# Two hybrid mixer blocks on one core: matmuls without a reader at three places of TensorE's queue

## The chip, the cores and the metric

The kernel runs on one core of a Trainium2 chip. The metric is the device time of one execution in microseconds (us), less is better. TensorE (PE) does the matmuls and the transposes, VectorE (DVE) and ScalarE (ACT) the elementwise work, SyncE (SP) only issues the transfers. Each engine works through its own queue in the order in which the program was written; semaphores are the only thing that ties the queues together.

## The reference

One sequence of 256 tokens, width 1024, fp32. First two layers of a block with four mixers side by side and a convolved feed-forward, then two layers of another kind. Cut to what the change touches (one of the first two layers):

```
h = rms_norm(x, mix_norm_g[l])
proj = einsum("bsd,dc->bsc", h, w_in[l])
o_moba = moba_mixer(...)            # softmax attention
o_mla  = mla_mixer(...)             # latent attention, then softmax
o_sb   = stick_breaking_mixer(...)  # z = q k^T; exp(log_sigmoid(z) - sum of later softplus) @ v
o_ssm  = mamba2_mixer(...)          # causal conv, (C B^T) * exp(decays) @ x, gated norm
heads = rms_norm(stack([o_moba, o_mla, o_sb]), head_out_g[l])
x = x + einsum("bsc,cd->bsd", concat([heads, o_ssm]), w_out[l])
h = rms_norm(x, ffn_norm_g[l])
x = x + einsum("bsf,fd->bsd", silu(gate) * up, ffn_w_out[l])
```

The sum of the later softplus in `o_sb` is a matmul with a triangular matrix. The second layers (sparse attention, retention, window attention, pooling) are not touched.

## The kernel before

`DEPTH` is 2, so there are two first mixers (`mixer1(0)` and `mixer1(1)`), each followed by a feed-forward `ffn`, then four more feed-forwards with an `even` and an `odd` mixer between them. The feed-forwards are dense matmuls.

In a first mixer every engine runs two generators, lane A (`moba_and_sticks`: softmax attention, then stick breaking) and lane B (`mla_and_ssm`: latent attention, then the state space mixer). `together` takes one step of lane A, one of lane B, and so on; a bare `yield` or `others(n)` leaves turns to the other lane. So the order of each queue is fixed when the program is built, and an instruction that waits holds up everything behind it on its engine, also the other lane's.

Lane A uses PSUM banks 0 to 3, lane B banks 4 to 7. `places[SEQ]` numbers half banks of 256 columns.

The stick-breaking part goes over two key tiles, `kt` = 1 (keys 128 to 255) and then `kt` = 0. For each: TensorE computes four heads' scores (L715); VectorE (L1553, L1554) and ScalarE (L1127, L1128) make a softplus of them; VectorE finishes it (L1558, L1559) and signals `sb_sp`; TensorE multiplies it with the triangular matrix into banks 2 and 3 (L723, for `kt` = 0 also L725); VectorE subtracts (L1564), ScalarE takes the exponential (L1131), VectorE masks (L1570) and signals `sb_a`, for which the next L715 or the product with the values (L645) waits.

The end of the state space part in lane B: TensorE spreads the running sums (L785) and multiplies C with B (L791); VectorE makes the arguments of the decays (L1624) and signals `ssm_arg`; ScalarE takes the exponential (L1169, L1170); VectorE multiplies (L1633) and signals `ssm_m`; TensorE multiplies with the values (L645). Between them stands lane A's norm matmul (L624). Behind that L645 come `out_ahead` and `project_out` (L534), the output projection, with one more L624 inside.

A record in the profile is one pass over the columns; every fp32 matmul of this kernel leaves two records, so "x24" are 12 matmuls. (The instruction order further down counts matmuls.)

Of the kernel before, what the change touches and what calls it, by code (L numbers as in the profile page):

```python
# [35 lines left out]
SEQ = 256  # L36
# [43 lines left out]
def others(n=1):  # L80

    for _ in range(n):
        yield
# [147 lines left out]
def build_program(nc, wmix, wfi, wfo, wmla, params, consts, masks, xin, positions, out):  # L231
# [8 lines left out]
    with ExitStack() as ctx:  # L240
        def sb(name, shape, dt=F32):
            return ctx.enter_context(nc.sbuf_tensor(name, shape, dt))

        PS = ctx.enter_context(nc.psum_tensor("PS", [P, 8, 512], F32))
# [3 lines left out]
        con = sb("con", [P, CC["end"]])  # L248
# [75 lines left out]
        S = Signals(*[ctx.enter_context(nc.semaphore(n)) for n in SIGNALS.split()])  # L324
# [7 lines left out]
        ident, ones, blk = C("ident", P), C("ones", P), C("blk", P)  # L332
# [185 lines left out]
        def _(pe):  # L518
            upto, take = counter(), chunk_counter()
# [129 lines left out]
            def softmax(a, fill=iter(())):  # L649
# [19 lines left out]
                if a.copy_to is not None:  # L669
                    yield  # L670
                    pe.wait_ge(S.pv_copied, upto(S.pv_copied))

            def moba_and_sticks(l, base, ahead):

                def both_v():

                    w = use(2, base, KD, 512)
                    for bank, (t0, tl) in zip((2, 3), TILES1):
                        for k in range(KD):
                            mm = pe.matmul(PS[:, bank, :], H[:, k, t0:t0 + tl], w[:, k, :], start=k == 0, stop=k == KD - 1)  # L680
                            if k == KD - 1 and bank == 3:
                                mm.then_inc(S.prod_done, 1)
                            if k % 4 == 3:
                                yield

                def sticks_qk():
                    w = use(3, base, KD, 512)
                    for i in range(4):
                        mm = tiles(w, [(P * i, P, 4 + i)], SEQ)
                        if i == 3:  # L690
                            mm.then_inc(S.prod_done, 1)
                        yield

                if l == 0:
                    take()
                    pe.wait_ge(S.w_first, 16)
                    w = wat(0, KD, 512)
                else:
                    w = use(0, base, KD, 512)
                from_gained(w, [(P * i, P, i) for i in range(4)], SEQ, 7).then_inc(S.prod_done, 1)  # L700
                normed_input()
                yield
                yield from norm_rope(moba_qk(l), both_v())
                pe.wait_ge(S.v_ready, upto(S.v_ready))
                yield from softmax(moba_soft(), sticks_qk())
                yield from norm_rope(head_norm(lane_a, l, 0))

                yield
                pe.wait_ge(S.qk_ready, upto(S.qk_ready))
                for kt in (1, 0):  # L710
                    R = SEQ - P * kt
                    if kt == 0:
                        pe.wait_ge(S.sb_a, upto(S.sb_a))
                    for i, h in enumerate(HEADS1):
                        mm = pe.matmul(places[SEQ][:, i, 0:R], half(2 + h // 2, h, SBQ)[:, P * kt:P * kt + P],  # L715
                                       half(h // 2, h, SBQ)[:, P * kt:SEQ], start=True, stop=True)
                    mm.then_inc(S.sb_z, 1)
                    yield from others(4)
                    pe.wait_ge(S.sb_sp, upto(S.sb_sp))
                    for j in range(2):  # L720
                        o = PS[:, 2 + j, 0:2 * R].rearrange("p (h t) -> p h t", h=2)
                        own = W2 if kt == 0 else QK[:, 4:8, :]
                        mm = pe.matmul(o, C("later", P), own[:, 2 * j:2 * j + 2, 0:R], start=True, stop=kt == 1)  # L723
                        if kt == 0:
                            mm = pe.matmul(o[:, :, P:SEQ], ones, QK[:, 4 + 2 * j:6 + 2 * j, 0:P], start=False, stop=True)  # L725
                    mm.then_inc(S.sb_tail, 1)
                    yield from others(4)
                pe.wait_ge(S.sb_a, upto(S.sb_a))
                values(lane_a, SEQ, TILES1, 4)
                yield  # L730
                yield from norm_rope(head_norm(lane_a, l, 2))
                yield from out_ahead(base, 6, ahead, SEQ, KD, PER1, 4, range(6))

            def mla_and_ssm(l, base):

                at, qk = lane_b1.at, lane_b1.QK

                def mla_v():
                    tokens(wm[:, 1152:1408].unsqueeze(1), 0, 256, TILES1, [(at // 2, 0), (at // 2, 256)],
                           src=CKV.unsqueeze(1), kt=1).then_inc(S.sub_done, 1)  # L740
                    yield

                def ssm_in(c, width, places_):

                    w = use(c, base, KD, width)
                    for i, place in enumerate(places_):
                        mm = tiles(w, [(P * i, P, at + place)], SEQ)
                        if i == len(places_) - 1:
                            mm.then_inc(S.prod_done, 1)
                        yield  # L750


                tiles(use(1, base, KD, 484), [(0, P, at), (P, P, at + 1), (2 * P, P, at + 2), (3 * P, 96, at + 4),
                                              (3 * P + 96, 4, at + 5)], SEQ).then_inc(S.prod_done, 1)
                yield
                yield from norm_rope(mla_c(l))
                pe.wait_ge(S.kr_ready, upto(S.kr_ready))
                pe.wait_ge((S.wm_in0, S.wm_in1)[l], 16)
                tiles(wm[:, 0:768].rearrange("p (k c) -> p k c", k=2), [(96 * h, 96, at + h) for h in range(4)], SEQ,
                      src=CQ, kt=2, rows=96)  # L760
                for h in range(4):
                    o = places[SEQ][0:96, at + 4 + h, :]
                    pe.matmul(o, wm[:, 768 + 96 * h:864 + 96 * h], CKV[:, 0:SEQ], start=True, stop=False)
                    mm = pe.matmul(o, ident[0:96, 0:96], KR[0:96, 0:SEQ], start=False, stop=True)
                mm.then_inc(S.sub_done, 1)
                yield
                yield from norm_rope(mla_qk(l, 0))
                yield from norm_rope(mla_qk(l, 1), mla_v())
                pe.wait_ge(S.vb_ready, upto(S.vb_ready))
                yield from softmax(mla_soft(), ssm_in(4, 512, SSM_Z + SSM_XBC[0:2]))  # L770
                yield from norm_rope(head_norm(lane_b1, l, 1), ssm_in(5, 256, SSM_XBC[2:4]))

                yield from others(4)
                pe.wait_ge(S.ssm_dt, upto(S.ssm_dt))
                pe.wait_ge(S.ssm_xc, upto(S.ssm_xc))
                for kt in range(2):
                    pe.transpose(PS[:, at // 2 + 1, 4 * kt:4 * kt + 4], dt_[:, P * kt:P * kt + P], ident[0:4, 0:4])
                    pe.transpose(PS[:, at // 2 + 1, 8 + 4 * kt:12 + 4 * kt], acum[:, P * kt:P * kt + P], ident[0:4, 0:4])
                    for n in range(2):
                        c0 = (2 * kt + n) * P  # L780
                        mm = pe.transpose(PS[:, at // 2, c0:c0 + P], qk[:, n, P * kt:P * kt + P], ident)
                mm.then_inc(S.ssm_tr, 1)
                yield from others(2)
                for h in range(4):
                    pe.matmul(places[SEQ][:, at + 4 + h, :], C("sel", 512, 4)[:, P * h:P * h + P], acum[:, 0:SEQ],  # L785
                              start=True, stop=True)
                pe.wait_ge(S.vb_ready, upto(S.vb_ready))
                for kt in range(2):
                    for g in range(2):
                        lo, c0 = HD * g, 256 * kt  # L790
                        mm = pe.matmul(PS[:, at // 2 + g, c0:c0 + SEQ - P * kt], qk[lo:lo + HD, 2, P * kt:P * kt + P],  # L791
                                       qk[lo:lo + HD, 3, P * kt:SEQ], start=True, stop=True)
                mm.then_inc(S.ssm_cb, 1)
                yield from others(4)
                pe.wait_ge(S.ssm_m, upto(S.ssm_m))
                values(lane_b1, SEQ, TILES1, 0, place=4)
                yield
                yield from norm_rope(ssm_out(l))
# [1236 lines left out]
```

## Time and profile before

| what | value |
|---|---|
| median of 3 runs | 2087.88 us (2087.84 to 2088.58) |
| the profiled execution's own time | 2087.75 us |
| its span, first to last instruction | 2086.0 us |
| TensorE busy | 1924.2 us, 92% of the span |
| VectorE busy | 1131.0 us, 54% |
| ScalarE busy | 717.0 us, 34% |
| mean granted TensorE clock | 0.948 of full speed |

The first mixers lie at about 20 to 212 us and 400 to 604 us of the span; what is told here of the one holds, with other clock steps, for the other. The granted clock of TensorE has two levels in this trace, 1.00 (2.4 GHz) and 0.50 (1.2 GHz).

### The profile page before, as it was taken

Reading aid. Unit: us, or ns where it says so; the run is one execution under the profiler, and the core shown is the slowest. Engines: PE = TensorE matmul, PEld = TensorE weight load, DVE = VectorE, ACT = ScalarE, POOL = GpSimd, SP = SyncE. Lnnn points to the kernel's source line nnn. Section 1 sums busy time; section 2 is a strip of 40 time slices with the busy share of each in tenths; the row PEclk is TensorE's granted clock in tenths of the full one; section 3 lists DMA queues with packets and bytes.
Section 4 is the critical chain, followed back from the end, with each engine's and each line's share of the span. In section 5 each row is a group of like instructions: output and inputs, shape, how many; then the busy total and the mean of one; then the engine's idle time right before and its main releaser. Section 6 shows DMA issues by size and latency. Waiting matters only on the chain.

```text
span 2086.0 us, 31244 instructions
## 1 busy us (share of the span) xinstructions
PE 1924.2 (92%) x12692; PEld 1726.6 (83%) x12692; DVE 1131.0 (54%) x1810; ACT 717.0 (34%) x908; POOL 0.2 (0%) x4
## 2 busy tenths in 40 slices
PE   7988899998689999999989888899999999689998
PEld 5666899967489999999845746799999999469998
DVE  3543787524558866765234122366657753536763
ACT  2332555213335544343001222233343331324432
POOL 0000000000000000000000000000000000000000
PEclk9988999999799999999999976899999999769999
DMA  6120455430125554454222210344544553105553
GB/s 246 64 81 21 165 184 212 176 121 28 74 100 182 186 198 159 166 200 180 96 85 113 81 61 1 132 172 180 187 158 180 172 191 139 46 29 193 181 196 127
DMA packets 36033, 284.97 MB, mean 137 GB/s; under 512 B 4720, under 2 KB 6896, under 8 KB 7920
## 3 DMA queue, kind: packets, MB, share of 16 engines
q1 hardware_dynamic: 35952, 283.82, 37.8%
q8 instruction: 60, 0.98, 0.2%
q14 instruction: 21, 0.17, 0.0%
HBM read 282.75 MB, written 1.05 MB: 136 GB/s over the span
## 4 chain that ended last, share of the span: by engine, by line
PE 84%; DVE 9%; ACT 5%; DMA 1%; issue 1%; ACTq 0%; DVEq 0%
PE PS L926 17%; PE PS L927 17%; PE PS L928 17%; PE PS L592 10%; PE PS L534 6%; PE PS L601 4%; PE PS L645 3%; PE PS L569 3%; DVE split L1383 2%; ACT split L1033 2%; PE PS L680 1%; PE PS L624 1%; PE PS L655 1%; PE PS L872 1%; ACT more L1091 1%
## 5 line engine op out<-in xcount | busy, mean ns | idle before, releaser
L926 PE MATMUL PS<-Hhi,split 128*128 128x256 f32 (+1 forms) x2112 | 603.1, 286 | 14.5 <-DVE Hlo L1376 7.0
L1383 DVE TENSOR_TENSOR split<-wa,split 128x2048 fp32r<-128x2048 f32 (+1 forms) x180 | 450.6, 2503 | 280.9 <-ACT split L1033 280.9
L927 PE MATMUL PS<-Hlo,split 128*128 128x256 f32 (+1 forms) x2112 | 602.5, 285 | 0.0
L928 PE MATMUL PS<-Hhi,split 128*128 128x256 f32 (+1 forms) x2112 | 600.5, 284 | 0.0
L1033 ACT CAST split<-wa 128x2048 fp32r<-128x2048 f32 (+1 forms) x180 | 373.3, 2074 | 158.4 <-PE PS L928 148.9
L926 PEld LDWEIGHTS PS<-Hhi,split 128*128 128x128 f32 x2112 | 400.2, 190 | 20.8 <-DVE split L1383 10.0
L928 PEld LDWEIGHTS PS<-Hhi,split 128*128 128x128 f32 x2112 | 399.4, 189 | 0.0
L927 PEld LDWEIGHTS PS<-Hlo,split 128*128 128x128 f32 x2112 | 399.2, 189 | 0.1
L926 PE MATMUL PS<-hidhi,split 128*128 128x256 f32 (+1 forms) x1056 | 300.8, 285 | 6.4 <-DVE hidlo L1854 3.5
L928 PE MATMUL PS<-hidhi,split 128*128 128x256 f32 (+1 forms) x1056 | 299.9, 284 | 0.0
L927 PE MATMUL PS<-hidlo,split 128*128 128x256 f32 (+1 forms) x1056 | 299.1, 283 | 0.0
L592 PE MATMUL PS<-H,wa 128*128 128x272 f32 (+3 forms) x976 | 227.7, 392 | 9.4 <-DVE more L1482 3.6
L592 PEld LDWEIGHTS PS<-H,wa 128*128 128x128 f32 (+2 forms) x976 | 182.7, 189 | 48.3 <-DVE more L1482 3.7
L926 PEld LDWEIGHTS PS<-hidhi,split 128*128 128x128 f32 x1056 | 198.5, 188 | 8.3 <-DVE hidlo L1854 4.3
L927 PEld LDWEIGHTS PS<-hidlo,split 128*128 128x128 f32 x1056 | 199.2, 189 | 0.0
L928 PEld LDWEIGHTS PS<-hidhi,split 128*128 128x128 f32 x1056 | 198.3, 188 | 0.0
L1277 ACT ACTIVATE W<-W 128x256 f32<-128x256 f32 (+1 forms) x132 | 56.1, 425 | 259.4 <-DVE W L1834 247.5
L534 PE MATMUL PS<-MIX,wa 128*128 128x256 f32 (+1 forms) x576 | 137.0, 401 | 7.2 <-DMA wa<-in_wmix 4.7
L534 PEld LDWEIGHTS PS<-MIX,wa 128*128 128x128 f32 x576 | 114.4, 200 | 28.0 <-DMA wa<-in_wmix 5.1
L1018 ACT ACTIVATE sq<-X 128x272 f32<-128x272 f32 (+1 forms) x72 | 29.9, 425 | 246.3 <-DVE X L1401 246.3
L1844 DVE SCALAR_TENSOR_TENSOR W<-PS,par,W 128x254 f32<-128x254 f32 (+1 forms) x176 | 76.9, 478 | 23.7 <-ACT W L1270 16.3
L1401 DVE SCALAR_TENSOR_TENSOR X<-PS,X 128x256 f32<-128x256 f32 (+1 forms) x80 | 33.4, 426 | 93.1 <-PE PS L534 56.5
(219 smaller groups left out, 1577.5 us busy)
## 6 DMA issues: line engine op xcount, KB each, us to landing
wa<-in_wfi SPq DMA_DIRECT2D x132, 1024.0 KB, 4.8
wa<-in_wfo SPq DMA_DIRECT2D x48, 1408.0 KB, 6.0
wa<-in_wmix SPq DMA_DIRECT2D x23, 2048.0 KB, 7.6
wa<-in_wmix SPq DMA_DIRECT2D x8, 1024.0 KB, 4.9
wa<-in_wmix SPq DMA_DIRECT2D x5, 1536.0 KB, 6.5
wa<-in_wmix SPq DMA_DIRECT2D x2, 1936.0 KB, 11.4
wm<-in_wmla SPq DMA_DIRECT2D x2, 704.0 KB, 10.9
con<-in_consts SPq DMA_DIRECT2D x1, 1026.0 KB, 11.3
```

Source lines behind the costliest of these rows:

```text
L534: mm = pe.matmul(PS[:, m, 0:T], w[:, k, P * j:P * j + P], MIX[:, k, m0:m0 + T], start=first and k == ks[0], stop=last and k == ks[-1])
L569: mm = pe.matmul(places[T][0:m, place, 0:T], w[:, k, c0:c0 + m], HP[:, k, 0:T], start=k == 0, stop=k == KD - 1)
L592: mm = pe.matmul(places[T][0:m, place, 0:T], w[0:rows, k, c0:c0 + m], src[0:rows, k, 0:T], start=k == 0, stop=k == kt - 1)
L601: mm = pe.matmul(PS[0:tl, bank, at:at + n], src[:, k, t0:t0 + tl], w[:, k, c0:c0 + n], start=k == 0, stop=k == kt - 1)
L645: mm = pe.matmul(places[T][:, lane.at + place + pair, t0:T], lane.VP[0:tl, kt, head0 + h, :], lane.PT[0:tl, kt, HEADS1[h] if T == SEQ else ...
L926: pe.matmul(o, hi, xhi, start=first, stop=False)
L927: pe.matmul(o, hi, xlo, start=False, stop=False)
L928: return pe.matmul(o, lo, xhi, start=False, stop=last)
L1033: act.copy(whi[n % 2][:, 0:width], wa[:, slot, 0:width]).then_inc(S.w_hi, 1)
L1277: act.activation(W2[:, r % 2, 0:T], W1[:, 2 * (r % 2), 0:T], ACT.Silu).then_inc(S.silu_done, 1)
L1383: dve.tensor_tensor(out=wlo[n % 2][:, 0:width], in0=wa[:, c % 2, 0:width], in1=whi[n % 2][:, 0:width].bitcast(F32), op=ALU.subtract).then_ ...
L1844: ins = dve.scalar_tensor_tensor(out=w, in0=PS[:, 2 * r + j, 0:T - s], scalar=tap, in1=w, op0=ALU.mult, op1=ALU.add)
```

## The change

A new helper `keep_busy(bank, n)` issues n matmuls of the 128x128 matrix of ones with 256 columns of the table of constants, into the first 256 columns of a PSUM bank; nobody reads the result. It is called at three places of each first mixer: with n = 9 for `kt` = 1 and n = 4 for `kt` = 0 ahead of the wait on `sb_sp`, into bank 2, and with n = 8 into bank 7 ahead of the wait on `ssm_m`; there a wait on `ssm_arg` is put ahead of the new matmuls, since bank 7 is read until then.

```
+            def keep_busy(bank, n):
+
+                for _ in range(n):
+                    pe.matmul(PS[:, bank, 0:SEQ], ones, con[:, 0:SEQ], start=True, stop=True)
...
                     yield from others(4)
+                    keep_busy(2, 9 if kt else 4)
                     pe.wait_ge(S.sb_sp, upto(S.sb_sp))
...
                 yield from others(4)
+                pe.wait_ge(S.ssm_arg, upto(S.ssm_arg))
+                keep_busy(7, 8)
                 pe.wait_ge(S.ssm_m, upto(S.ssm_m))
                 values(lane_b1, SEQ, TILES1, 0, place=4)
```

No other engine's queue changes. The lines behind the new ones shift in their numbers: L715 becomes L720, L723 L729, L725 L731, L785 L791.

**First place (A), TensorE, stick breaking with `kt` = 1.** The difference of the order; L662 are the transposes of lane B's softmax, L723 the triangular products, L645 the product with the values of lane B, L676 the new matmuls.

```order
 L592 MATMUL PS<-H,wa 128x256 x8
 L662 MATMUL PS<-con,more 128x128 [waits sm_p]
 L662 MATMUL PS<-con,more 128x128 x7
-L723 MATMUL PS<-QK,con 128x256 [waits sb_sp]
-L723 MATMUL PS<-QK,con 128x256
+L676 MATMUL PS<-con 128x256 x9
+L729 MATMUL PS<-QK,con 128x256 [waits sb_sp]
+L729 MATMUL PS<-QK,con 128x256
 L645 MATMUL PS<-more,VP 128x256 [waits sm_ptc]
```

The nine new matmuls stand behind the transposes, and so behind the wait on `sm_p`, and ahead of the triangular products.

**Second place (B), TensorE, stick breaking with `kt` = 0.** Before, from the scores of the four heads on:

```order
L715 MATMUL PS<-MIX 128x256 [waits sb_a]
L715 MATMUL PS<-MIX 128x256 x3
L723 MATMUL PS<-W,con 128x512 [waits sb_sp,nr_done]
L725 MATMUL PS<-QK,con 128x2x128
L723 MATMUL PS<-W,con 128x512
```

The same place of the changed kernel:

```order
L720 MATMUL PS<-MIX 128x256 [waits sb_a]
L720 MATMUL PS<-MIX 128x256 x3
L676 MATMUL PS<-con 128x256 [waits nr_done]
L676 MATMUL PS<-con 128x256 x3
L729 MATMUL PS<-W,con 128x512 [waits sb_sp]
```

Four new matmuls stand between the scores and the triangular products, and the wait on `nr_done` (lane B's head norm, L1451 of VectorE), which the triangular product had, now stands on the first of them.

**Third place (C), TensorE, the end of the state space part.** The difference of the order; L624 is lane A's norm matmul, L645 the product with the values.

```order
 L624 MATMUL PS<-W,con 128x256 [waits nr_sq]
 L624 MATMUL PS<-W,con 128x256
+L676 MATMUL PS<-con 128x256 [waits ssm_arg]
+L676 MATMUL PS<-con 128x256 x7
 L645 MATMUL PS<-more,VP 128x256 [waits ssm_m]
 L645 MATMUL PS<-more,VP 128x256
```

Eight new matmuls stand between the norm matmul and the product with the values; the first waits for `ssm_arg`, which VectorE signals one step ahead of `ssm_m`.

## Rows read from the trace of the kernel before

**Rows 1.** The page: busy time by engine, and granted TensorE clock in 40 slices.

```profile
PE 1924.2 (92%) x12692; PEld 1726.6 (83%) x12692; DVE 1131.0 (54%) x1810; ACT 717.0 (34%) x908; POOL 0.2 (0%) x4
...
PEclk9988999999799999999999976899999999769999
```

**Rows 2.** Windows over both first mixers: stretch, its length, busy by engine, clock, DMA.

```profile
116.00:211.00 95.00, 74.82 (x325) 61.01 (x323) 41.98 (x83) 29.36 (x50) 0.00 (x0) 0.84 0.16 56
508.00:602.00 94.00, 73.34 (x331) 59.44 (x329) 42.39 (x84) 29.37 (x50) 0.00 (x0) 0.87 0.15 56
```

**Rows 3.** Chain that ended last, first mixer: start us, us, what.

```profile
128.19 1.97 PE PS L662 x8
130.15 1.62 PE PS L723 x4
131.77 2.62 PE PS L645 x16
...
142.16 1.11 PE PS L715 x8
...
151.71 1.67 DVE more L1600 x4
...
161.99 4.68 PE PS L645 x16
...
169.48 2.70 DVE more L1624 x8
...
173.82 2.70 DVE more L1633 x8
...
188.50 22.46 PE PS L534 x104
```

**Rows 4.** Timeline of the first mixer, PE and DVE, idle before in brackets.

```profile
143.36 1.23 DVE L1553 TENSOR_SCALAR W<-PS 128x1024 f32<-128x1024 f32 x1 [9.34 <-PE PS L715]
...
145.76 0.87 DVE L1451 SCALAR_TENSOR_TENSOR MIX<-more,par 128x256 f32<-128x256 f32 x2
...
150.69 2.04 PE L723 MATMUL PS<-W,con 128*128 128x512 f32 x2 [7.46 <-DVE W L1559]
...
155.08 0.78 PE L725 MATMUL PS<-QK,con 128*128 128x256 f32 x2
158.45 0.20 PE L777 MATMUL PS<-con,G 4*128 4x4 f32 x1 [2.59 <-ACT more L1165]
...
169.36 1.13 PE L624 MATMUL PS<-W,con 128*128 128x256 f32 x4
176.56 5.49 PE L645 MATMUL PS<-more,VP 128*128 128x256 f32 x16 [6.07 <-DVE more L1633]
...
187.48 1.03 PE L624 MATMUL PS<-more,con 128*128 128x256 f32 x4
```

**Rows 5.** Timeline of the second mixer, PE.

```profile
522.68 1.13 PE L723 MATMUL PS<-QK,con 128*128 128x256 f32 x4 [0.23 <-DVE QK L1559]
...
568.88 4.33 PE L645 MATMUL PS<-more,VP 128*128 128x256 f32 x16 [6.07 <-DVE more L1633]
573.04 5.35 PE L534 MATMUL PS<-MIX,wa 128*128 128x256 f32 x24
578.23 1.03 PE L624 MATMUL PS<-more,con 128*128 128x256 f32 x4
```

**Rows 6.** Windows with the granted clock (third figure from the end), both mixers.

```profile
128.20:131.40 3.20, 3.20 (x12) 2.83 (x13) 1.82 (x3) 1.07 (x2) 0.00 (x0) 0.50 0.90 379
...
165.60:170.40 4.80, 4.80 (x27) 3.58 (x25) 0.92 (x3) 1.07 (x2) 0.00 (x0) 0.99 0.01 3
...
176.60:182.60 6.00, 6.00 (x18) 5.19 (x19) 1.14 (x4) 0.00 (x0) 0.00 (x0) 0.50 0.00 0
...
519.30:521.30 2.00, 0.00 (x0) 0.00 (x0) 1.40 (x3) 1.68 (x5) 0.00 (x0) 1.00 0.60 131
...
568.90:571.70 2.80, 2.80 (x9) 2.44 (x10) 0.72 (x2) 0.00 (x0) 0.00 (x0) 0.50 0.00 0
```

## Prediction

> **What bounds the kernel now.** I read the page first. TensorE is busy for 92% of the span and its granted clock is at or near full almost everywhere; the slices in which it sinks are the mixers [rows 1]. The windows over the last half of the two first mixers, the only code that the change touches, show a mean clock of 0.84 and 0.87 and a TensorE that is busy for 74.8 of 95.0 us and 73.3 of 94.0 us [rows 2]. So there are some 20 idle microseconds in each, and some time at half speed behind them.
>
> Next I read the chain that ended last through the first mixer, because an idle TensorE costs only where the chain runs through it, and an extra matmul costs only there too. From 128.19 us to 143.26 us the chain is TensorE alone, one matmul behind the other: the transposes L662, L723, L645, the projections of lane B, and L715 [rows 3, 4]. Then it leaves TensorE for VectorE (L1553 at 143.36 and on through L1600), touches TensorE for L645 at 161.99, goes through L1624, ScalarE and L1633, and comes back to TensorE at 176.56. From there on it stays with L645 and L534 to the end of the mixer [rows 3, 4].
>
> Last I looked at the three places in the timeline, with the order of the changed kernel beside it: is TensorE idle exactly where the new matmuls stand?
>
> **The price of one.** A new matmul is two records of 256 columns. The nearest form is L534, 128 rows and 256 columns: 104 records in 22.46 us at full clock, 0.216 us each [rows 3]. So nine cost 18 x 0.216 = 3.89 us, four 1.73 us, eight 3.46 us at full clock, and twice that at half. The cheapest 256-column record in the rows is L715 with 64 rows, 1.11 us for 8, 0.139 us [rows 3]; I take 0.216, since the new ones have all 128 rows, and keep 0.139 for the range.
> The Trainium skill (TensorE: Matmul & The Clock Gate, section Back-to-back issue gap) puts a matmul alone at its columns divided by 2.4 GHz plus 2.5 ns, by my estimate 0.109 us for 256 columns. By that price the sum below would be -1.0 us instead of +2.9 us. The trace's fp32 records of the same width do not agree, at 0.216 us each; the measurement decides.
>
> **Place A, nine matmuls, `kt` = 1.** The wait of TensorE there, ahead of L662, is for lane B's softmax, and the new matmuls stand behind L662 in the queue. What they stand ahead of, L723, waited for nothing in the first mixer (it follows L662 at 130.15) and for 0.23 us in the second [rows 3, 5]. So they fill no wait: they push back L723 and all that follows. Nothing behind takes the delay up: TensorE goes without a gap to L715, and VectorE stands idle for 9.34 us until L715 is done [rows 4]. In the first mixer the clock is at half for 128.2 to 131.4 us [rows 6]; some of the new matmuls run in that stretch, but they displace L723 and a bit of L645 from it, which then run at full clock. The delay is thus the full-clock price in either case: +3.89 us in the first mixer, 3.89 - 0.23 = +3.66 us in the second. Together +7.55 us.
>
> **Place B, four matmuls, `kt` = 0.** Here is a real wait: L723 stood idle for 7.46 us [rows 4]. The first new matmul waits for `nr_done`, signalled at 145.76 + 0.87 = 146.63 us, and four take 1.73 us at full or 3.46 us at half clock, so they end by 150.09 us, ahead of L723's 150.69. They cost nothing; the cover is what is left of that wait, 0.6 us at the worse clock. Without the cover up to 3.46 us of delay would first eat the slack behind. They also give nothing: L723 and L725 end at 155.86, and the next on TensorE, L777, waits until 158.45 for ScalarE [rows 4]; the chain runs through VectorE's L1560 and L1600 at that time [rows 3]. Faster triangular products are waited for by nobody. Zero.
>
> **Place C, eight matmuls, ahead of `ssm_m`.** TensorE ends L624 at 169.36 + 1.13 = 170.49 us. `ssm_arg` comes with the end of L1624 at 172.18 us, `ssm_m` with the end of L1633 at 176.52 us [rows 3, 4]. The new wait holds nothing but the new matmuls and L645, which waits for the later signal anyway. Eight take 3.46 us at full clock and end at 175.64, 0.9 us ahead of `ssm_m`: no cost. The gain: L645, and L534 behind it, found the clock at half until 182.6 us in the first mixer and 571.7 us in the second [rows 6]. From the start of L645 to the next L624 the trace has 187.48 - 176.56 = 10.92 us and 578.23 - 568.88 = 9.35 us [rows 4, 5]. At full clock the same work is 2.62 us for L645 (as at 131.77) plus 24 x 0.216 = 5.18 us for the 24 records of L534, 7.80 us [rows 3, 5]. If TensorE is kept going up to L645, the gain is 3.12 us and 1.55 us, and L534 behind runs without a gap to the end, so it is the chain's. Together -4.67 us.
> For this the clock must still be up when the new matmuls begin, after 170.49 to 172.18, 1.7 us of idleness. A gap of about 2.1 us left it at full in the second mixer (519.3 to 521.3) and at half in the first (the stretch from 128.2) [rows 6]; the shorter gap is more likely to be passed over than not.
>
> **Sum.** +7.55 + 0 - 4.67 = +2.88 us on the profiled execution's 2087.75 us, 2090.6 us. The median of the three runs lies 0.13 us above that execution, so I put the changed kernel's median at 2090.8 us, +0.14%. A measurement of this kernel tells a change from none at about 0.2%, 4.2 us; the forecast is inside that.
>
> **The rivals.**
> - *Half clock at C, slower.* If the clock falls in the 1.7 us ahead of the new matmuls in both mixers, they begin at half. The trace shows the clock rise some 6.1 us after L645's start in the first mixer and 2.9 us after it in the second [rows 4 to 6]. With half speed for t us, the eight take 3.46 + t/2, 4.9 to 6.5 us, against the 4.34 us between the two signals: L645 starts 0.6 to 2.2 us late, though at full clock. That adds 1.2 to 4.4 us over both mixers; with the middle, +5.7 us, 2093.6 us. It is a slowdown by more than 0.2% once L645 is late by more than 0.65 us in each. For it: the gap of the first mixer at 128 us. Against: the gap here is shorter, and in one mixer alone it is worth only +0.6 to +2.2 us.
> - *The new matmuls do not hold the clock, slower.* They multiply constants. Were they not to count as work, L645 would gain nothing and be late by 6.92 - 4.34 = 2.6 us in each mixer: 7.55 + 5.2 = +12.7 us, 2100.6 us. Against: the stretch 165.6 to 170.4, half of it matmuls of only four rows with a table of constants (L785), had a clock of 0.99 [rows 6].
> - *Cheap records.* At 0.139 us a record, place A costs 2.50 + 2.27 us, and the sum is +0.1 us, 2088.0 us. The price by the page of the Trainium skill above is of this kind. Against: no record of 128 rows and 256 columns is that cheap in the rows.
> - *The clock stays up from B to C.* Then L645 at 161.99 would also run at full clock, 2.62 instead of 4.68 us in each mixer: 2.88 - 4.1 = -1.2 us, 2086.7 us. Against: 3.4 us of idleness remain ahead of the matmuls at B, and nothing is put into the gap between L725 and L777.
> - *Place A is covered, faster.* If something else ended later than L715, A would cost nothing and C's gain stand alone: -4.67 us, 2083.2 us, -0.22%. It decides where VectorE has at least 3.9 us of other work ahead of L1553; it has an idle stretch of 9.34 us there instead [rows 4].
>
> **How the numbers follow.** The forecast, including a fall of the clock ahead of C in one mixer, has 0.64, half clock at C in both 0.17, matmuls that do not hold the clock 0.03, cheap records 0.06, a clock that stays up 0.05, a covered A 0.05. The forecast's own range is 2089.6 to 2092.6 us. The range of 8 in 10 reaches from just below the clock that stays up, 2086.5 us, to a little over the middle of the half-clock case, 2094.0 us; outside are the covered A, the matmuls that do not hold the clock and the worst of the half-clock case. Slower by over 0.2% are most of the half-clock case, the matmuls that do not hold the clock and the upper edge of the forecast: 0.25. Faster by over 0.2% is only the covered A: 0.05. The rest, 0.70, is within 0.2%.
>
> **What would show it.** In the changed kernel's timeline: 18 records of the new line directly behind L662 at about 130 us, no idle time ahead of the triangular product, and L715's successor some 3.9 us later than before, with VectorE's wait ahead of L1553 longer by as much. At B, the new records start with the end of L1451, and L777 still waits for ScalarE. At C, 16 records from `ssm_arg` on, a wait of under 1 us ahead of L645, and 7.8 us from L645 to the next L624 in both mixers at a clock of 1.00. The prediction is wrong if the triangular product at A still has a wait ahead of it, if the records come at well under 0.216 us, or if the windows behind C show 0.50.

## The result and the profile after

The changed kernel takes 2094.65 us (median), against 2087.65 us for the kernel before in the same comparison: +7.0 us, ratio 1.0037, 95% interval 1.0026 to 1.0049. That is slower by more than the 0.2% that a measurement can tell, and above the forecast range (2090.8 us, 2086.5 to 2094.0). One of its eight runs was disturbed (3007.9 us) and is left out of the ratio. The profiled execution took 2094.14 us, 6.39 us more than that of before.

The page shows a longer span and, all the same, a granted clock that is at or above that of [rows 1] in the first mixers (the first 12 slices):

```profile
span 2092.3 us, 31410 instructions
...
PEclk9999999999899999999999887899999999869999
```

First the places that the change touches, in the timeline of TensorE, first mixer (start us, us, engine, line, with the idle time before in brackets; one row is of VectorE). It answers to [rows 3, 4]:

```profile
128.54 1.09 PE L662 MATMUL PS<-con,more 128*128 128x128 f32 x8 [2.12 <-DVE more L1520]
129.47 4.05 PE L676 MATMUL PS<-con 128*128 128x256 f32 x18
133.35 1.03 PE L729 MATMUL PS<-QK,con 128*128 128x256 f32 x4
...
145.97 1.23 DVE L1561 TENSOR_SCALAR W<-PS 128x1024 f32<-128x1024 f32 x1 [9.34 <-PE PS L720]
...
149.30 3.78 PE L676 MATMUL PS<-con 128*128 128x256 f32 x8 [3.46 <-DVE MIX L1459]
153.21 2.05 PE L729 MATMUL PS<-W,con 128*128 128x512 f32 x2
...
161.06 0.19 PE L783 MATMUL PS<-con,G 4*128 4x4 f32 x1 [4.09 <-ACT more L1173]
...
172.21 1.13 PE L624 MATMUL PS<-W,con 128*128 128x256 f32 x4
175.07 5.41 PE L676 MATMUL PS<-con 128*128 128x256 f32 x16 [1.74 <-DVE more L1632]
180.32 2.78 PE L645 MATMUL PS<-more,VP 128*128 128x256 f32 x16
182.93 5.35 PE L534 MATMUL PS<-MIX,wa 128*128 128x256 f32 x24
188.12 1.03 PE L624 MATMUL PS<-more,con 128*128 128x256 f32 x4
```

The reader sees three things. At A the 18 records follow L662 without a gap and L729 follows them without a gap. The four at B end just as L729's operands come, and L783 still waits 4.09 us for ScalarE. At C the sixteen take 5.41 us, not 3.46, and L645 starts right behind them with no wait at all: it is late. But from the start of L645 to the next L624 it is 7.80 us, as worked out, where before it was 10.92.

The second mixer, answering to [rows 5]:

```profile
521.53 1.09 PE L662 MATMUL PS<-con,more 128*128 128x128 f32 x8 [2.12 <-DVE more L1520]
522.46 4.05 PE L676 MATMUL PS<-con 128*128 128x256 f32 x18
526.35 1.03 PE L729 MATMUL PS<-QK,con 128*128 128x256 f32 x4
...
567.83 5.41 PE L676 MATMUL PS<-con 128*128 128x256 f32 x16 [1.74 <-DVE more L1632]
573.08 2.78 PE L645 MATMUL PS<-more,VP 128*128 128x256 f32 x16
575.70 5.35 PE L534 MATMUL PS<-MIX,wa 128*128 128x256 f32 x24
580.88 1.03 PE L624 MATMUL PS<-more,con 128*128 128x256 f32 x4
```

Windows of the changed kernel (stretch, length, busy by engine, clock third from the end): C in the first mixer, what follows it, C in the second mixer, and three stretches of the even mixer, far behind anything that the change touches.

```profile
175.20:178.50 3.30, 3.30 (x9) 2.70 (x10) 1.84 (x6) 2.63 (x4) 0.00 (x0) 0.56 0.00 0
178.60:216.00 37.40, 33.69 (x158) 29.08 (x156) 13.73 (x30) 8.45 (x15) 0.00 (x0) 0.99 0.17 60
...
567.70:571.00 3.30, 3.17 (x8) 2.57 (x9) 1.66 (x6) 2.78 (x4) 0.00 (x0) 0.56 0.00 0
...
1159.60:1167.40 7.80, 7.80 (x25) 5.43 (x25) 1.74 (x4) 1.01 (x1) 0.00 (x0) 0.66 0.13 50
1167.40:1184.50 17.10, 17.10 (x65) 13.86 (x65) 0.00 (x0) 2.03 (x2) 0.00 (x0) 0.86 0.00 0
1192.00:1208.40 16.40, 16.39 (x64) 13.34 (x65) 1.73 (x4) 0.00 (x0) 0.00 (x0) 0.90 0.00 1
```

To see where the time went I took VectorE, whose 1810 instructions are the same in both kernels, and subtracted the start of each one in the trace of before from its start in the trace of the changed kernel:

| instruction of VectorE, start before | changed minus before |
|---|---|
| 143.36 us, L1553 of the first mixer, behind A | +2.61 us |
| 189.56 us, in the first output projection | +0.64 us |
| 497.64 us, early in the second mixer | +1.49 us |
| 539.16 us, behind A in the second mixer | +3.49 us |
| 586.28 us, second output projection | +2.65 us |
| 1095.03 us, even mixer | +2.84 us |
| 1220.14 us, even mixer | +9.33 us |
| 1291.30 us, even mixer | +7.79 us |
| 2080.46 us, the last | +6.36 us |

Each of these differences is between one execution and another, and they scatter without any edit. Five kernels of the experiments are the same as before up to an edit at about 575 us or later: at 189.56 us they stand at -2.02, -1.67, -1.07, -1.01 and +0.34 us. So in the mixers a difference of up to some 2 us in one trace need not come from the edit; the 6.5 us told next are well above that.

At 586 us, in the second output projection, the changed kernel is 2.65 us behind; the forecast for all was 2.88. The other 3.7 us come in the even mixer, whose instructions are untouched: 6.5 us are lost between 1095 and 1220 us, and some are regained behind. The timelines of TensorE show what was lost. Before:

```profile
1153.32 2.10 PE L624 MATMUL PS<-W,con 128*128 128x272 f32 x8 [1.33 <-ACT W L1064]
...
1156.75 5.45 PE L872 MATMUL PS<-more 80*128 80x272 f32 x24 [0.95 <-DVE more L1745]
1162.13 14.93 PE L592 MATMUL PS<-H,wa 128*128 128x272 f32 x64
...
1184.36 14.93 PE L592 MATMUL PS<-H,wa 128*128 128x272 f32 x64 [3.07 <-DVE MIX L1482]
```

Changed:

```profile
1156.16 2.10 PE L624 MATMUL PS<-W,con 128*128 128x272 f32 x8 [1.33 <-ACT W L1072]
...
1159.60 7.86 PE L880 MATMUL PS<-more 80*128 80x272 f32 x24 [0.95 <-DVE more L1753]
1167.39 17.33 PE L592 MATMUL PS<-H,wa 128*128 128x272 f32 x64
...
1192.01 16.62 PE L592 MATMUL PS<-H,wa 128*128 128x272 f32 x64 [3.06 <-DVE MIX L1490]
```

The gaps are the same to 0.01 us (1.33, 0.95 and some 3.07), but the three groups behind them take 2.41, 2.40 and 1.69 us longer, 6.5 us together, with a clock of 0.66, 0.86 and 0.90 in place of 1.00. The windows of before over the same groups:

```profile
1156.80:1162.10 5.30, 5.30 (x24) 3.85 (x24) 1.74 (x4) 0.97 (x1) 0.00 (x0) 1.00 0.16 68
1162.20:1177.00 14.80, 14.80 (x66) 12.29 (x66) 0.00 (x0) 2.03 (x2) 0.00 (x0) 1.00 0.00 1
1184.40:1199.10 14.70, 14.70 (x64) 12.18 (x65) 1.67 (x4) 0.00 (x0) 0.00 (x0) 1.00 0.00 0
```

I call this the dip.

The experiments ask two questions: what do A, B and C do in the mixers, and why is there a dip?

### The profile page after: what moved, and what is told of

Read it like the earlier page. It is cut to its first block, busy times and chain, and to the rows that moved or that the text cites. A ratio compares the mean times of both kernels' runs of the same rounds, so it can differ in the third digit from the quotient of the medians.

```text
span 2092.3 us, 31410 instructions
## 1 busy us (share of the span) xinstructions
PE 1943.9 (93%) x12776; PEld 1742.5 (83%) x12776; DVE 1131.4 (54%) x1810; ACT 717.0 (34%) x908; POOL 0.2 (0%) x4
## 3 DMA queue, kind: packets, MB, share of 16 engines
HBM read 282.75 MB, written 1.05 MB: 136 GB/s over the span
## 4 chain that ended last, share of the span: by engine, by line
PE 85%; DVE 9%; ACT 5%; DMA 1%; issue 1%; ACTq 0%; DVEq 0%
PE PS L934 17%; PE PS L935 17%; PE PS L936 17%; PE PS L592 10%; PE PS L534 6%; PE PS L601 4%; PE PS L645 3%; PE PS L569 3%; DVE split L1391 2%; ACT split L1041 2%; PE PS L685 1%; PE PS L624 1%; PE PS L676 1%; PE PS L880 1%; PE PS L655 1%
```

## The experiments

Theory 1 is the forecast's silent step: a delay or a saving in the mixers passes through everything behind as it is. Theory 2: where TensorE's clock falls in the later mixers depends on when they come, so equal instructions take different times. Ratios are to the kernel before, run beside each. "At 586", "at 1095" and "at 1220" below are the difference of the start of the same VectorE instruction from the trace of before, as in the table above; each comes from the one execution that was profiled, the median from all.

### One place at a time

Place A alone (`keep_busy` for `kt` = 0 and the lines ahead of `ssm_m` taken out):

```
-                    keep_busy(2, 9 if kt else 4)
+                    if kt:
+                        keep_busy(2, 9)
...
-                pe.wait_ge(S.ssm_arg, upto(S.ssm_arg))
-                keep_busy(7, 8)
```

> Only the nine matmuls at place A. Theory 1 (a delay is passed on as it is): 18 records of 0.216 us on the chain in each mixer, +7.5 us in all (2095.2 us), all of it in the two first mixers, and nothing changes behind them. Theory 2 (the granted clock in the later mixers depends on when they come): the two mixers add between 5 and 7.6 us, and the even mixer adds or takes off more than 1 us although its instructions are the same.

Measured: 2094.88 us, ratio 1.0035 (1.0023 to 1.0047), +7.2 us. At 586 +7.21 us, at 1220 +7.29, at the end +7.09: all of it in the two mixers, no dip. Theory 1 would do for this kernel. The price of A is as forecast (7.55).

Place C alone, as in the change (A and B taken out):

> Only the wait on ssm_arg and the eight matmuls at place C. Theory 1: the changed kernel showed the eight taking 5.41 us there and the product with the values starting 1.07 us late; so -3.1 + 1.1 us in the first mixer and -1.55 + 1.1 us in the second, -2.5 us in all (2085.2 us), nothing behind. Theory 2: the same -2.5 us at the end of the second mixer, but another total, off by more than 1 us either way. A rival of both: without A the gap ahead falls otherwise to the clock, the eight run at full speed, and the mixers give -4.7 us.

Measured: 2087.64 us, ratio 1.0001 (0.9992 to 1.0010). At 586 -2.62 us, at 1220 +4.05, at the end +1.00: the mixers gave the 2.6 us, and a dip took them back. The timeline at C is that of the changed kernel, with the same late start:

```profile
173.27 5.41 PE L676 MATMUL PS<-con 128*128 128x256 f32 x16 [1.74 <-DVE more L1631]
178.52 2.78 PE L645 MATMUL PS<-more,VP 128*128 128x256 f32 x16
```

Place B alone:

> Only the four matmuls at place B. All theories of the mixers: they stand in a wait of 7.46 us and end ahead of the triangular product, 0.0 us within 1 us at the end of the second mixer. Theory 1: total 0 (2087.7 us). Theory 2: total 0 too where the mixers end at the same time as before; if they end some tenths of a us otherwise, up to 1 us more.

Measured: 2090.51 us, ratio 1.0012 (1.0003 to 1.0021). At 586 +1.10 us, at 1220 +1.05, no dip. The profiled execution then lost 2.3 us more near its end (+3.39), in the last feed-forward. B does not gain, and +1.1 us at the end of the second mixer is just outside the 1 us that was expected: it came where the clock was at half in L662 of the second mixer (granted clock 0.62 from 521.5 to 526.0 us, L662 1.82 us where the changed kernel shows 1.09), not at B itself. Two kernels below that have no B show the same there (L662 1.84 us with the memsets, 1.75 us in the kernel before with 144 columns), so this is not put down to B.

Place C filled from its beginning, so that there is no idle time ahead of the new matmuls:

```
                 yield from others(4)
+                keep_busy(2, 13)
                 pe.wait_ge(S.ssm_m, upto(S.ssm_m))
```

> Only place C, filled from its beginning: thirteen matmuls into the free bank 2 right behind the norm matmul, without the wait on ssm_arg, 26 x 0.216 = 5.6 us in a gap of 6.07 us. The clock has no gap ahead of them in which to fall, so both theories give 7.8 us from the product with the values to the next norm matmul in both mixers, -4.7 us at the end of the second mixer. Theory 1: -4.7 us in all (2083 us). Theory 2: the later mixers add or take off more than 1 us to that; where they take the steps of the runs with a dip of the clock near 1160 us, +4 us, about -1 us in all.

Measured: 2092.33 us, ratio 1.0020 (1.0011 to 1.0030). In the first mixer the filling does what it should: 26 records in 5.78 us, L645 on time and at full clock. In the second mixer it does not: the same 26 records take 6.71 us, and L645 starts behind them without a wait, late.

```profile
169.32 5.78 PE L676 MATMUL PS<-con 128*128 128x256 f32 x26
175.55 2.88 PE L645 MATMUL PS<-more,VP 128*128 128x256 f32 x16 [0.46 <-DVE more L1639]
...
562.27 6.71 PE L676 MATMUL PS<-con 128*128 128x256 f32 x26
568.82 2.78 PE L645 MATMUL PS<-more,VP 128*128 128x256 f32 x16
```

In the first output projection (189.56 us) the kernel is 4.02 us ahead. But at 586 it is 1.61 us ahead, and at 1220 it is 5.98 us behind. So the expected -4.7 us at the end of the second mixer failed, in two places. In the second mixer the clock had fallen before the filling began (0.52 from 560.6 to 564.0 us), while TensorE had been working without a gap since 552.72 us; from there to 586 the kernel gained only 0.48 us. And 1.4 us were given back where the first feed-forward begins; its first product came sooner, at 213.2 us, but the clock was at half for longer behind it:

```profile
213.00:219.50 6.50, 6.29 (x30) 6.32 (x31) 5.31 (x9) 4.44 (x5) 0.00 (x0) 0.51 0.07 28
```

From 1095 us (-0.46) to 1220 us lies a dip. The ten executions fall into two groups of five, 2089.3 to 2091.1 and 2093.6 to 2095.4 us; the profiled one, with the dip, is of the upper. Whether those of the lower group had none was not seen.

Place A moved ahead of the wait of the transposes, where TensorE is idle for 2.12 us:

```
             def softmax(a, fill=iter(())):
...
                     yield from others_or(fill, 4)
+                    if a.T == SEQ and a.lane is lane_b1 and qt:
+                        keep_busy(2, 4)
                     pe.wait_ge(S.sm_p, upto(S.sm_p))
```

> Only place A, moved: four matmuls ahead of the wait of the transposes L662 (2.12 us of idleness) instead of nine behind them. They take 1.73 us at full clock and fit, so the delay of 3.9 us in each mixer is gone: 0 to -1.7 us at the end of the second mixer, the latter where the clock no longer falls ahead of the transposes as it did in the first mixer. Theory 1: 2086 to 2087.7 us. Theory 2: up to 6 us more with the dip.

```profile
125.82 1.89 PE L652 MATMUL PS<-con 128*128 128x256 f32 x8
128.10 1.09 PE L669 MATMUL PS<-con,more 128*128 128x128 f32 x8 [0.39 <-DVE more L1519]
129.43 1.13 PE L730 MATMUL PS<-QK,con 128*128 128x256 f32 x4 [0.23 <-DVE QK L1566]
```

In front of the wait, four cost nothing: 0.39 us of the wait are left. The transposes run at 1.09 us, but so they do in some kernels with no edit ahead of them. At 586 the kernel is 1.22 us ahead, no more than the scatter told above; at 1220 it is 5.34 us behind (a dip), and the median is 2090.73 us, ratio 1.0016 (1.0006 to 1.0025). Position and number were changed together: at 0.216 us a record four behind the wait would cost 1.73 us, and nine, 3.89 us, would not fit into 2.12 us ahead of it. So what is shown is that four ahead of the wait are covered; the total again hides that.

### Pure delays

Nothing of the change, but n matmuls without a reader at the start of the second first mixer's output projection, where TensorE is busy without a gap:

```
                 left = [k for k in range(kt) if k not in done]
+                if T == SEQ and per == PER1 and base:
+                    keep_busy(7, n)
```

With n = 3 and n = 6:

> The kernel before with three matmuls without a reader at the start of the second first mixer's output projection, 1.30 us. Theory 1: +1.3 us, 2089.0 us. Theory 2: less than that where the half-clock stretches behind take some of it up, or 4 us and more where the even mixer falls into the dip near 1160 us; not a straight line with the +10 us that six of them gave.

> None of the change; six matmuls without a reader at the start of the second first mixer's output projection, where TensorE is busy without a gap at full clock: a pure delay of 12 x 0.216 = 2.59 us for all that follows, about the 2.65 us by which the changed kernel ends its second mixer later. Theory 1: +2.6 us in all (2090.3 us). Theory 2: the even mixer adds 3 to 4 us more, as in the changed kernel, +6 us (2094 us), with the same feed-forwards around it.

Measured: 2095.15 us, ratio 1.0034 (1.0022 to 1.0045), for 1.30 us of work; 2097.84 us, ratio 1.0053 (1.0040 to 1.0067), for 2.59 us. At 1095 they stand at -1.43 and +2.75 us, at 1220 at +5.01 and +9.19: both have a dip of 6.4 us. Theory 1 is dead: neither of these kernels has an edit within 500 us of the place, and none of their executions is as fast as any of before (2092.75 us and more, against at most 2089.46).

The same on top of the changed kernel:

> The changed kernel with three more matmuls without a reader at the start of the second first mixer's output projection, a pure delay of 6 x 0.216 = 1.30 us. Theory 1: 1.3 us slower than the changed kernel, 2096 us. Theory 2: the even mixer begins at another moment between two clock steps, so its extra 3.7 us may go: then the total is about 2092 us, faster than the changed kernel with less work.

> The changed kernel with six more at the same place, 2.59 us. Theory 1: 2097.3 us, 2.6 us over the changed kernel. Theory 2: not 2.6 us over it but off by more than 1 us either way, with the difference lying in the even or the odd mixer.

Measured: 2098.03 us, ratio 1.0047 (1.0030 to 1.0063), and 2097.29 us, ratio 1.0046 (1.0029 to 1.0063). The profiled execution with three has the dip (+3.25 us at 1095, +9.70 at 1220), that with six has none (+6.41 and +6.41) and took 2094.08 us, no more than the changed kernel; its three other executions took 2096.43 to 2099.26. The medians did not fall, so my guess that three would take the dip away was wrong; these runs say only that an added delay does not simply add, and that the executions of one kernel can differ.

### What brings the dip

First I tried to lengthen one of the gaps ahead of it:

```
                         dve.wait_ge(S.rt_s, upto(S.rt_s))
+                        if g == 0 and kt == 2:
+                            for n in range(3):
+                                dve.memset(small[:, 61 + n:62 + n], 0.0)
```

> The kernel before, with three one-column memsets of VectorE ahead of the last masking of the even mixer's first retention group, so that TensorE's gap ahead of that group's product with the values (0.95 us at 1155.8 us) becomes some 0.2 to 0.5 us longer. Nothing of the change. Theory 1: +0.5 us at most, no dip. Theory 2: the granted clock falls there as it does in the changed kernel, and these memsets cost about 6 us; if it does not fall, the length of that one gap is not what decides, but where the gaps stand between the clock's steps.

Measured: 2087.87 us, ratio 1.0002 (0.9992 to 1.0011), no dip. But the gap was 0.98 us in place of 0.95:

```profile
1157.47 5.45 PE L872 MATMUL PS<-more 80*128 80x272 f32 x24 [0.98 <-DVE more L1748]
```

The memsets were hidden, so nothing was tried. Inconclusive.

Then the smallest push that I could make, close by: one matmul without a reader (144 or 256 columns, two records) in the even mixer, ahead of a projection at 1136 us in which TensorE is busy without a gap, into a bank that this projection writes later. With it comes a third theory: something of the change brings the dip about, wherever it lies.

```
                 pe.wait_ge(S.ix_relu, upto(S.ix_relu))
+                pe.matmul(PS[:, 3, 0:144], ones, con[:, 0:144], start=True, stop=True)
                 for k in range(2):
                     tiles(use(7 + k, base, KD, 512), ...
```

On the changed kernel:

> The changed kernel with one more matmul of 144 columns without a reader in the even mixer, ahead of the projection at 1136 us; it delays what follows by some 0.24 us. Theory 2 (the place between the clock's steps decides): the dip goes, and the kernel is about 3.5 us faster than the changed one, 2091 us, although it does more. Theory 3 (something of the change brings the dip about wherever it lies): 0.2 us slower, 2094.9 us, with the dip.

> The same with 256 columns, some 0.43 us of delay. Theory 2: past the favourable place again, so the dip is there, and 2094 to 2098 us. Theory 3: 2095.1 us with the dip.

On the kernel before:

> The kernel before with 144 columns, 0.24 us of delay. Theory 2: at the edge; either 2087.9 us without the dip, or about 2094 us with it. Theory 3: 2087.9 us, no dip.

> The kernel before with one matmul of 256 columns at that place, 0.43 us of delay. Theory 2: the dip comes, and it is about 6.5 us slower than before, 2094 us. Theory 3: 2088.1 us, no dip.

Measured:

| kernel | median us | ratio to before (95%) | at 1095 | at 1220 |
|---|---|---|---|---|
| changed | 2094.65 | 1.0037 (1.0026 to 1.0049) | +2.84 | +9.33 |
| changed, 144 columns more | 2090.75 | 1.0015 (1.0005 to 1.0024) | +2.41 | +2.65 |
| changed, 256 columns more | 2100.62 | 1.0058 (1.0041 to 1.0074) | +4.46 | +11.34 |
| before, 144 columns more | 2094.82 | 1.0030 (1.0019 to 1.0042) | -0.10 | +6.59 |
| before, 256 columns more | 2094.21 | 1.0028 (1.0016 to 1.0039) | +0.37 | +7.24 |

Some 0.24 us of useless work took the dip away from the changed kernel and made it 3.9 us faster by the medians (ratio 1.0015 in place of 1.0037, each to the kernel before run beside it); the same matmul brought the dip into the kernel before and cost 6.5 us. The executions do not overlap: 2094.1 to 2101.0 us in the changed kernel's seven, 2090.1 to 2093.0 in the ten with 144 columns; 2086.0 to 2089.3 in 19 of before, 2093.1 to 2095.3 in the seven with 144 columns. The changed kernel with 144 columns:

```profile
1159.40 5.45 PE L881 MATMUL PS<-more 80*128 80x272 f32 x24 [0.95 <-DVE more L1754]
1164.78 14.93 PE L592 MATMUL PS<-H,wa 128*128 128x272 f32 x64
...
1187.00 14.93 PE L592 MATMUL PS<-H,wa 128*128 128x272 f32 x64 [3.07 <-DVE MIX L1491]
```

The kernel before with 144 columns:

```profile
1156.90 8.24 PE L873 MATMUL PS<-more 80*128 80x272 f32 x24 [0.95 <-DVE more L1746]
1165.07 16.91 PE L592 MATMUL PS<-H,wa 128*128 128x272 f32 x64
...
1189.26 16.62 PE L592 MATMUL PS<-H,wa 128*128 128x272 f32 x64 [3.06 <-DVE MIX L1483]
```

The same three groups behind the same gaps, 6.5 us apart. Theory 2 holds, and theory 3 falls: the dip goes with the change in place and comes without it.

### A version that beats both

The early C, and eight matmuls more in the idle time ahead of each of the first two feed-forwards:

```
                 if not plain:
                     input_norm(T)
+                    keep_busy(7, 8)
```

> Thirteen matmuls at place C in bank 2 as in the early filling, and eight more ahead of each of the first two feed-forwards, in the gap of 3.49 us between the norm matmul (L529) and the first product, bank 7. Both theories: -4.7 us of place C and, if the clock is at full there, 1.6 and 2.5 us less of half clock at the start of the feed-forwards, so 5 to 8 us less at the end of the second mixer's feed-forward start, none of it given back there. Theory 1: 2080 to 2083 us. Theory 2: 4 to 6 us more than that where the even mixer falls into its dip.

Measured: 2080.73 us, ratio 0.9964 (0.9952 to 0.9977), 6.9 us faster. The feed-forward follows the new matmuls without a gap, and its records start 0.12 us apart from 215.67 us on:

```profile
210.68 5.03 PE L676 MATMUL PS<-con 128*128 128x256 f32 x16
...
215.67 0.28 PE L933 MATMUL PS<-Hlo,split 128*128 128x256 f32 x1
215.79 0.28 PE L934 MATMUL PS<-Hhi,split 128*128 128x256 f32 x1
```

At 586 the kernel is 4.56 us ahead, at 1095 6.79 us and at the end 6.97, and there is no dip. The start of the first feed-forward took nothing back (2.96 us ahead at 189.56, 3.00 at 225.85). Not all that this kernel has over the early C alone is the feed-forwards' filling: here the fillers of C ran at full clock in both mixers (5.77 us each). With the moved A as well:

> The moved place A, the early place C and the filling ahead of the feed-forwards together. The mixers and the start of the feed-forwards: 6 to 9 us less than before. Theory 1: 2079 to 2082 us, faster than both kernels. Theory 2: the same with the dip of the even mixer, 2084 to 2088 us.

Measured: 2080.45 us, ratio 0.9965 (0.9953 to 0.9978); at 586 -5.43 us, at the end -7.61. The moved A adds nothing that the ratios can tell. Whether these two stand where no dip comes by luck was not tried; by the runs above, a later edit could bring it back.

## Why the prediction was wrong, step by step

- **What bounds the kernel** was right: the chain of the changed kernel runs through the new records at A and C.
- **The price of one** was right: 18 records from L662 to L729 took 133.35 - 129.47 = 3.88 us (forecast 3.89), 0.216 us each. The estimate of 0.109 us worked out from the Trainium skill (TensorE: Matmul & The Clock Gate, section Back-to-back issue gap) does not hold for these fp32 records.
- **Place A** was right in its price and path: no wait ahead of L729, A alone +7.2 us (forecast +7.55). One of the signs named was not: VectorE's wait ahead of L1561 (L1553 before) did not grow, it is still 9.34 us, because the VectorE work ahead of it waits for the triangular product too; what grew is the wait ahead of that work, L1572 (L1564 before), from 1.82 to 4.08 us. In the changed kernel's first mixer A cost only 2.26 us (from +0.35 at 128.05 to +2.61 at 143.36), since there the clock was not at half in L662 (1.09 us in place of 1.97 us [rows 3]). That is luck: nothing of the change stands ahead of L662 there, and the kernel with three matmuls at 575 us, the same as before so far, shows 1.09 us too:

```profile
127.77 1.09 PE L664 MATMUL PS<-con,more 128*128 128x128 f32 x8 [2.12 <-DVE more L1519]
```

- **Place B** was right at B itself: L729 starts with VectorE's delay and L783 still waits for ScalarE.
- **Place C** was mis-sized: -2.6 us alone in place of -4.67. The step that failed here is "the shorter gap is more likely to be passed over than not": after 1.74 us of idleness the clock fell under the new matmuls in both mixers (0.56 in 175.2 to 178.5 and in 567.7 to 571.0), they took 5.41 us where 4.34 us of the wait were left, and L645 came 1.07 us late in each. That is the rival "half clock at C", at the low end of its price (0.6 to 2.2 us each), and its chance was set too low.
- **The sum in the mixers** came out all the same, +2.65 us at 586 (forecast +2.88), by luck. In the traces A cost 2.26 and 3.32 us (forecast 3.89 and 3.66), C gave 1.97 and 0.84 (forecast 3.12 and 1.55), the start of the first feed-forward cost 1.13, the start of the second mixer gave 1.65, since a stretch at half clock that before has at 496.9 to 500.1 us (0.50) is missing in the changed kernel (1.00 at 498.3 to 501.7), and 0.35 us was there ahead of A. The forecast had the last three at nothing; that they make up for what A and C missed was not foreseen.
- **The step that made the total wrong** is the sum itself: it added the mixers' difference to the whole time and took all that lies behind them to be unchanged. The even mixer's dip added 3.7 us net. No rival spoke of it. With the dip taken away by 0.24 us of work, the changed kernel measures 2090.75 us, where 2090.8 was forecast; so it is the dip that carries the time out of the range, while the nearness of the rest is in part the luck just told.

Left open: what exactly decides whether the clock falls there. The runs show that the same gaps are passed or not passed by kernels that are 0.24 us of TensorE work apart, with the change and without it. A shift that adds no work to TensorE was not tried (the memsets were hidden), so shift and work are not told apart. The Trainium skill (TensorE: Matmul & The Clock Gate, section A second HAM failure mode: psum-queue depth-cycling) tells of a bf16 kernel whose TensorE idled briefly between groups of matmuls, often enough that its clock went down and up again and again. This trace agrees in so far as the gaps ahead of the dip are only 1.33 and 0.95 us; but the trace of before has the same gaps and no fall there.

## What to carry to other kernels

Look up in the order of the queue whether a filler stands ahead of the wait that it is to fill or behind it; behind it, it is a pure delay at the full price. Fill a wait from its first moment and up to its end, and fill the next one too: a saving that leads into an idle stretch can be partly given back at half clock. That is no guarantee: of the six waits at C filled so in the three kernels that do it, five ran at full clock, and in one the clock had fallen before the filling began. And where a kernel has many short gaps, a difference of a few us between two versions can come from a clock step far from the edit: compare the starts of the same instructions along both traces before believing the total, look at kernels without an edit for the scatter, and push the suspected stretch by a fraction of a us to see whether it flips.

## What was not expected of the hardware

An added matmul of 0.24 us moved the total by -3.9 us in one kernel and by +6.5 us in another. The dip began while TensorE worked: the clock was at 1.00 from 1158.0 to 1162.0 us, which holds the start of L880 at 1159.60, and at 0.50 from 1162.0 to 1172.2 us, with no idle time of TensorE in it. In the kernel with the early C, too, the clock fell within matmuls without a gap: 1.00 from 557.4 to 560.4 us, 0.50 from 560.8 to 564.0. And a first product that came 3.8 us sooner (213.2 us in place of 217.0) brought the feed-forward only some 2.5 us, because the clock stayed at half behind it.
